# One ScalarE stream, two orders: reading an accumulator before or after casting the weights of a later unit

## The diff under test

In ScalarE's loop the wait for the projection of unit u comes ahead of the cast. In units 4 (the fourth Q unit, `EARLY`) to 32 (the last retention gate) `read_out(u)` stands directly behind that wait, ahead of `high` and of the SSD work of the unit; from unit 33 (`U_GPOOL`) to 44 it stays where it was. No other engine's stream is edited.

```diff
                     if u == 0:
                         norm_rstd(l)
+                    eng.wait_ge(*of(proj, u + 1))
+                    if EARLY <= u < U_GPOOL:
+                        read_out(u)
                     if whole(l, u) + 2 < DEPTH * UNITS:
                         high(whole(l, u) + 2)
-                    eng.wait_ge(*of(proj, u + 1))
                     even = S_SSD <= u < S_SST and (u - S_SSD) % 2 == 0
                     if even:
 
@@ -1000,7 +1002,7 @@
                            s_bt, t + 1)
                         if t > 0:
                             ssd_decay(t)
-                    if EARLY <= u < U_OUT:
+                    if U_GPOOL <= u < U_OUT:
                         read_out(u)
```

## The computation

```python
def mixer_layer(x, ...):
    h = rmsnorm(x, norm_w)
    proj = jnp.einsum('bld,de->ble', h, w_in)              # 1024 -> 5648
    z, xbc, dt_raw, q, k, v, g_ret, u, g_pool = split_cols(proj, IN_SIZES)
    xbc, conv_new = causal_conv(xbc, conv_buf, conv_w, conv_b)          # with silu
    dt = jax.nn.softplus(dt_raw + dt_bias)
    y, h_new = ssd_chunked(xs, dt, a, bm, cm, h0)          # chunks of 128, exp(cumulated dt * a)
    y_ssd = rmsnorm((y + xs * d_skip) * jax.nn.silu(z), ssd_norm_w)
    o, s_new = retention_chunked(rotary(q), rotary(k), v, ret_s)
    y_ret = rmsnorm(o, ret_norm_w) * jax.nn.silu(g_ret)
    pm, pool_new = multiscale_pool(u, pool_buf, start_pos, pool_w, pool_scale)
    y_pool = pm * jax.nn.silu(g_pool)
    x = x + jnp.einsum('ble,ed->bld', jnp.concatenate([y_ssd, y_ret, y_pool], axis=-1), w_out)
```

## Baseline

| | |
|---|---|
| median of 3 runs | 989.06 us (988.36 to 989.19) |
| the profiled execution's own time | 989.6 us |
| its span | 987.8 us |
| TensorE matmul (PE) busy | 947.3 us, 96% |
| VectorE (DVE) busy | 690.0 us, 70% |
| ScalarE (ACT) busy | 441.7 us, 45% |
| granted TensorE clock, mean | 0.987 |
| chain that ended last | PE 79%, DVE 10%, ACT 7%, DMA 2%, issue 1% |

### One profiled run, no edit

How to read it: one execution, slowest core, us unless ns; L and a number is a source line. 1 busy time by engine, 2 the same in 40 slices (tenths; PEclk the granted TensorE clock), 3 DMA queues, 4 the chain that set the end, 5 groups by cost and what they waited for, 6 DMA issues and landing times.

```text
span 987.8 us, 18745 instructions
## 1 busy us (share of the span) xinstructions
PE 947.3 (96%) x7934; PEld 905.9 (92%) x7934; DVE 690.0 (70%) x931; ACT 441.7 (45%) x717; POOL 44.1 (4%) x148
## 2 busy tenths in 40 slices
PE   5899999999999999999989999999999999999994
PEld 5799999999998879999989999999989987999993
DVE  5689678877895578664547967777679667576443
ACT  6443354334775137632344335533277632744222
POOL 0000011110010000000000001111101000000000
PEclk9999999999999999999999999999999999999997
DMA  6233321224234443422434242221524442552212
GB/s 262 78 115 103 118 65 65 71 77 175 92 96 158 151 185 118 157 88 79 139 111 152 72 141 65 65 65 53 166 90 128 151 168 61 217 182 86 65 64 97
DMA packets 36677, 113.33 MB, mean 115 GB/s; under 512 B 11024, under 2 KB 11664, under 8 KB 35184
## 3 DMA queue, kind: packets, MB, share of 16 engines
q1 hardware_dynamic: 36336, 111.23, 33.8%
q0 software_dynamic: 256, 0.88, 0.3%
HBM read 94.63 MB, written 17.47 MB: 113 GB/s over the span
## 4 chain that ended last, share of the span: by engine, by line
PE 79%; DVE 10%; ACT 7%; DMA 2%; issue 1%; SPq 0%; DVEq 0%; ACTq 0%
PE acc L522 23%; PE acc L524 22%; PE acc L523 22%; DVE w_lo L1083 2%; ACT w_hi L842 2%; DVE h L1316 2%; PE misc L626 1%; ACT decay L929 1%; PE misc L612 1%; PE misc L679 1%; DVE h L1306 1%; DMA w_raw<-in_w 1%; PE misc L701 1%; PE acc L769 1%; ACT decay L936 1%
## 5 line engine op out<-in xcount | busy, mean ns | idle before, releaser
L522 PE MATMUL acc<-hin,w_hi 128*128 128x288 f32 x1568 | 470.5, 300 | 0.0
L524 PE MATMUL acc<-hin,w_lo 128*128 128x288 f32 x1568 | 463.2, 295 | 0.0
L523 PE MATMUL acc<-hin,w_hi 128*128 128x288 f32 x1568 | 463.2, 295 | 0.0
L522 PEld LDWEIGHTS acc<-hin,w_hi 128*128 128x128 f32 x1568 | 295.5, 188 | 12.6 <-issue 10.8
L842 ACT ACTIVATE w_hi<-w_raw 128x1024 fp32r<-128x1024 f32 x122 | 128.8, 1056 | 375.6 <-PE acc L524 371.7
L523 PEld LDWEIGHTS acc<-hin,w_hi 128*128 128x128 f32 x1568 | 295.5, 188 | 0.3
L524 PEld LDWEIGHTS acc<-hin,w_lo 128*128 128x128 f32 x1568 | 295.6, 189 | 0.0
L1083 DVE TENSOR_TENSOR w_lo<-w_raw,w_hi 128x1024 fp32r<-128x1024 f32 x122 | 148.8, 1220 | 137.3 <-ACT w_hi L842 137.1
L522 PE MATMUL acc<-mix,w_hi 128*128 128x288 f32 x384 | 117.3, 305 | 19.4 <-DVE w_lo L1083 11.7
L523 PE MATMUL acc<-mix,w_hi 128*128 128x288 f32 x384 | 115.6, 301 | 0.0
L524 PE MATMUL acc<-mix,w_lo 128*128 128x288 f32 x384 | 115.5, 301 | 0.0
(11 more groups left out here) (205 smaller groups left out, 1049.1 us busy)
## 6 DMA issues: line engine op xcount, KB each, us to landing
w_raw<-in_w SPq DMA_DIRECT2D x122, 512.0 KB, 3.6
decay<-cum_rows SPq DMA_DIRECT2D x8, 1024.0 KB, 5.7
h<-in_ssm SPq DMA_DIRECT2D x16, 512.0 KB, 5.9
out_ssm_s<-h SPq DMA_DIRECT2D x16, 512.0 KB, 6.5
x<-in_x SPq DMA_DIRECT2D x8, 576.0 KB, 5.9
x_kept<-x SPq DMA_DIRECT2D x4, 576.0 KB, 5.4
x<-x_kept SPq DMA_DIRECT2D x4, 576.0 KB, 7.4
out_y<-x SPq DMA_DIRECT2D x4, 576.0 KB, 2.8
```

The costliest lines, as they stand in the source:

```text
L522: pe.matmul(out, wh, hi, start=k == 0, stop=False)
L523: pe.matmul(out, wh, lo, start=False, stop=False)
L524: return pe.matmul(out, wl, hi, start=False, stop=k == KT - 1)
```

## Timing with the edit

New time over old: 1.0079, so slower.

The change makes the kernel slower: 997.1 us as the median of four runs (995.62 to 998.58), against 988.85 us for the kernel before (988.36 to 989.19). The ratio is 1.0079 with a 95% interval of 1.0067 to 1.0092, so 8.25 us are lost. The profiled execution took 998.58 us, the slowest of the four, and its span is 996.8 us.

What follows compares the result with a forecast made beforehand. TensorE, 96% of the span busy, was taken to bound the kernel. Terms of 0.6 + 2.0 + 2.0 + 1.4 = 6.0 us a layer, 12 us for both, less one, gave 1000.0 us, range 995.5 to 1004.0.

Steps and rivals of the forecast that it cites:

- The main cause: Retention gates of units 29 and 31: a SiLU read-out directly ahead of the exponential adds two table loads, 1.28 us each.
- the order is free in most of the units: Through most of units 4 to 32, the next unit's matmuls hide ScalarE's cast, VectorE's split and the read-out.
- The wait at the transpose of the stacked rows: TensorE's wait for VectorE, already 0.5 us a layer, grows by 0.6 us because the cast comes 0.63 us later.
- the exponential moves by 3.2 us: Units 29 and 31: load 1.28, read-out 0.65 and another load 1.28 delay the exponential (L936) by 3.2 us.
- the 2 us of stall there: TensorE at units 29 and 31: 1.2 of the 3.2 us are slack, so it stalls 2 us at each, every layer.
- The knock-on at the next turn: After the gates, the third turn and the read-out before the pooling product lose about 1.4 us more a layer.
- VectorE's multiplication: VectorE, nearly full behind the exponential, carries a delay of 3.2 us and then 5.5 us into pooling and state update.
- The 1 us taken off: Whole kernel: 1 us subtracted from the 12 us loss for what later waits absorb.
- The way to no loss: Earlier accumulator release lets TensorE run ahead and later waits swallow both stalls: 988.5 us; chance of within 0.2%: 0.07.

## Afterwards

### Why the prediction was right, and one term too large

The prediction was 1000.0 us (995.5 to 1004.0), slower with a chance of 0.90; 997.1 us were measured, a loss of 8.25 us where 11 were forecast.

The main cause was named rightly: the read-out of a retention gate uses SiLU, ScalarE's exponential tables are loaded at that point, and a SiLU directly ahead of the SSD decays' exponential makes ScalarE load tables twice more in units 29 and 31 of each layer (the first and the third retention gate), 1.283 us each time. With one-column SiLUs put in those places and nothing moved, the kernel took 995.37 us against 988.89 us; with the whole new order but Copy in place of SiLU in the two units (half the gate blocks then lack their SiLU) it took 990.12 us. So the loads alone are worth 6.5 us, and the order without them 1.2 us (0.2 to 2.1 by its interval).

That the order is free in most of the units was right too: with the change everywhere but in units 29 and 31 the kernel took 990.3 us (ratio 1.0009, 0.9998 to 1.0020). With it in these two alone it took 995.47 us.

The wait at the transpose of the stacked rows was forecast to grow by 0.6 us a layer, because the cast ahead of that chain comes a read-out later. It grew from 0.5 to 1.0 us.

The mis-sized step was "the exponential moves by 3.2 us" in unit 29, and with it the 2 us of stall there. What counts is the move measured from TensorE's turn of the chunk in the same unit (L598), since TensorE itself comes later after the change. The rows before:

```profile
248.45 1.06 ACT L842 ACTIVATE w_hi<-w_raw 128x1024 fp32r<-128x1024 f32 x1 [2.60 <-PE acc L524]
...
268.07 1.03 PE L598 MATMUL misc<-tab,xbc 128*128 128x128 f32 x8
268.32 1.06 ACT L842 ACTIVATE w_hi<-w_raw 128x1024 fp32r<-128x1024 f32 x1 [0.76 <-PE acc L524]
...
272.23 1.92 ACT L936 ACTIVATE decay<-decay 128x2048 f32<-128x2048 f32 x1
```

and TensorE's turn after:

```profile
268.99 1.06 PE L598 MATMUL misc<-tab,xbc 128*128 128x128 f32 x8
```

In unit 29 the exponential started 254.31 - 252.35 = 1.96 us later and the turn 0.26 us later, so it moved by 1.70 us, not 3.2. With some 1.2 us of slack TensorE lost 0.5 us: the first of the two loads ran while ScalarE was still waiting for the projection (load at 246.06, read-out at 248.65), where it costs nothing. The kernel before showed that idle time (2.60 us ahead of the cast at 248.45), so it could have been read. In unit 31 both loads stood in the way: ScalarE had only 0.76 us of idle time there (ahead of the cast at 268.32), and none after the change. The exponential started 276.38 - 272.23 = 4.15 us later and the turn 268.99 - 268.07 = 0.92 us later, so it moved by 3.23 us, as forecast; 2.0 us of stall were forecast there and 1.95 us measured.

The knock-on at the next turn was forecast at 1.4 us with the pooling product and came out at 1.07 us: TensorE was 280.74 - 277.77 = 2.97 us late at the second weighted sum and 291.97 - 287.93 = 4.04 us at that turn, and no more at the pooling product. VectorE's multiplication, which was to be 3.2 and then 5.5 us late, started 1.95 us (256.26 against 254.31) and then 4.15 us (278.33 against 274.18) late; that it carries its delay into that turn fits, but no run tests it by itself. The sum by the trace is 0.5 + 3.75 = 4.25 us a layer, or 8.5 us for both, where 6.0 and 12 were forecast. The 1 us taken off for waits that would swallow part of it did not appear: the 3.2 us that TensorE waits for the sample states are 3.2 us after the change as well. That 1 us brought the forecast nearer to the measurement for no reason that the trace shows.

The way to no loss, that an earlier release of accumulators would let TensorE run ahead, had nothing to work with: no wait of TensorE named a read-out before or after.

The Trainium skill, in ScalarE: Activation LUTs, section "Table sets: the hidden batching unit", says that functions come in table sets, that cheap ones such as copy and relu are in every set, and that calls should be batched by set. This case's traces agree: SiLU and Exp cost a load at each change of hands, while Copy in the two units and the clamps with Relu cost none.

### What to carry to other kernels

Before an activation is moved in ScalarE's stream, write down the sequence of functions in its new neighbourhood and count the changes between table sets; a move that costs nothing by durations can add loads on both sides of itself. Here a load cost time only where ScalarE had no idle time ahead of it and its consumer no slack, so go unit by unit: the same move with its two loads cost 0.5 us of TensorE in one unit and 2.0 us, with another microsecond behind it, two units later. A read-out that nobody waits for need not be moved at all; here the old order, which read two gates with SiLU between one exponential and the next, needed one load for both.

### What the runs showed of the hardware

A table load need not wait for the semaphore of the activation that needs it. In unit 29 it started at 246.06, 2.59 us before the read-out, which then waited another 1.31 us for TensorE. Elsewhere in the same stream the load ahead of the exponential L910 came only after its wait had ended (262.52, idle 3.38 us on TensorE).

A switch of tables cost little beyond the load itself: the load at 253.02 ends at 254.30, and the exponential starts at 254.31. The Trainium skill, in ScalarE: Activation LUTs, section "What ACT_TABLE_LOAD costs", gives about 1283 ns for the load, which agrees, and about 1380 ns more for a drain, which these traces do not show.

The profiled execution after the change lost about 1.5 us more in a place that no edit touches: from the second layer's sample retention product (L720) to the first of its state sums (L738) it took 688.63 - 675.22 = 13.41 us, against 683.15 - 671.24 = 11.91 us before. The windows of that stretch, before (busy us and count of each engine, granted clock, DMA share, GB/s):

```profile
672.00:676.00 4.00, 4.00 (x113) 3.98 (x111) 3.71 (x6) 0.00 (x0) 0.31 (x2) 1.00 0.33 104
676.00:680.00 4.00, 4.00 (x21) 4.00 (x20) 2.55 (x3) 0.00 (x0) 0.00 (x0) 0.57 0.00 0
680.00:684.00 4.00, 4.00 (x82) 3.84 (x85) 2.61 (x4) 2.62 (x6) 0.73 (x2) 1.00 0.07 23
```

and after:

```profile
676.00:680.00 4.00, 4.00 (x108) 3.98 (x105) 3.65 (x7) 0.00 (x0) 0.10 (x1) 0.81 0.41 128
680.00:684.00 4.00, 4.00 (x18) 4.00 (x18) 3.11 (x4) 0.00 (x0) 0.21 (x1) 0.50 0.00 0
684.00:688.00 4.00, 4.00 (x28) 4.00 (x27) 0.75 (x1) 2.50 (x6) 0.33 (x2) 0.84 0.00 0
```

The granted clock falls to half, from 2.4 to 1.2 GHz, around the end of the 128 small matmuls of L720 (64 x 64 weights, 64 x 8 out; they end near 675.1 before and 679.4 after), though TensorE is busy throughout, and it stayed down for longer in this execution. Of the 9.0 us by which its span is longer, 7.5 us lie in the two stretches measured above and 1.5 us here; the rest cancels.

The length of this dip does not follow the order of the read-outs. From L720 to L738 the traced executions of the six kernels took about 10.4, 11.9 or 13.4 us, in steps of 1.5 us: 11.9 us in both layers of the kernel before, 13.4 us in both layers with the change everywhere but in units 29 and 31, 10.4 and 11.9 us with it in these two alone. What sets the step no run shows. Two of these executions thus differ by up to 4.5 us here alone (22.3 against 26.8 us for both layers), so a gap of a microsecond, such as those of the two runs near 990 us, needs the medians and the stretch, not one span.
